# Weight lows of the first token group on VectorE, and the second group's attention steps placed one by one by an account of the engines' time

### What does this kernel compute?

```python
h = rmsnorm(x, g_pre)
q, k, v, ga, qi, ki, wi, bg, cg, hc, gb = split(h @ w_in)          # 2048 -> 7760 columns
iscore = sum_h(relu(qi_h @ ki.T) * wi_h)                            # 16 heads of 64
sel = top_k(where(admissible, iscore, -inf), k)                     # 256 keys a query (132 for streams)
attn = softmax(q @ k[sel].T * scale) @ v[sel]                       # 8 heads, 2 key/value heads, 128 wide
conv = bg * conv3(cg * hc)                                          # depthwise, causal, width 3
y = x + rmsnorm(concat(attn * silu(ga), conv * silu(gb)) @ w_out, g_post)
```

### Which lines change?

1. The weight lows of phase 1 are computed on VectorE by a new `weight_low(o)`, two operands ahead of the product, after the sums of the step. GpSimd starts with the first low of phase 2.
2. At the start ScalarE scales x22 (it did x21 and x12 before), VectorE only x11. The operand lows and sums of the last two blocks move up by a product or so, since lows of weights are threaded between them. `squares` on ScalarE are spread differently.
3. `finish` comes after the step's sum and low, and the last multiply of the gate pair (`gated`) is a step later, so VectorE no longer waits for Silu between them.
4. `timetable()` for phases 2 and 3 is replaced: `LINE` holds all steps but the rounds in one order, `SELECTED` all rounds, now one round a step. `placement()` walks through the slots with a running time for TensorE, ScalarE and VectorE and prices for each step. A step is placed when, by that account, it is ready no later than TensorE gets there; rounds are put in wherever VectorE is not more than about 2 us behind.

```diff
+def slot_work(slot):
+    n, s = divmod(slot, SLOTS)
+    act = 1.1 if s in (0, 4) else 0
...
+def placement():
+    placed, done, at = {}, {}, {}
+    pe = act = dve = now = 0.0
+    turn, picks = 0, 0
+    SLOT, HOP, LAND, SLACK = 1.37, 0.15, 4.5, 2.0
...
+    def round_time(step):
+        w = KEYS_S if step[1] == "s" else P * (step[1] + 1)
+        return 0.45 + 0.00208 * w + (1.0 if step == round_steps(step[1])[-1] else 0)
...
+        elif kind in ("IK", "KK", "VV"):
+            w = 512 if step[1] == "A" else 1024
+            act = max(act, now) + 0.2 + w * 0.00085
+            dve = max(dve, act + HOP) + (0.2 + w * 0.00105) * 1.5
...
+    def rounds_until(time, slot):
+        nonlocal picks
+        while picks < len(SELECTED):
+            step = SELECTED[picks]
+            opened = ("ISCS",) if step[1] == "s" else ("HEAD", step[1], IH // 2 - 1)
+            if opened not in done or dve + round_time(step) > time:
+                return
+            run(step)
+            placed.setdefault(slot, []).append(step)
+            picks += 1
+
+    for slot in range(SLOTS * NP + 2, SLOTS * (OUT_B - 1)):
+        busy_act, busy_dve = slot_work(slot)
+        pe += SLOT
+        act, dve = max(act, pe) + busy_act if busy_act else act, max(dve, pe) + busy_dve if busy_dve else dve
+        now = pe
+        while turn < len(LINE):
+            step = LINE[turn]
+            if slot < spilled_at(step) + 3 or ready(step) > pe + 0.1 or pe - now > 3.5:
+                break
+            rounds_until(pe + {"HEAD": 1.2, "PT": 1.3, "S": 0.5, "ZZ": 0.75}.get(step[0], 0) + SLACK, slot)
+            run(step)
+            placed.setdefault(slot, []).append(step)
+            turn += 1
+        rounds_until(pe + SLOT + SLACK, slot)
...
-            for o in range(OPS):
+            pool.wait_ge(sem_w_lo, OPS_A)
+            for o in range(OPS_A, OPS):
                 split_low(o)
...
+            def weight_low(o):
+                if o >= OPS_A:
+                    return
+                dve.wait_ge(sem_w_hi, o + 1)
+                r = o % RING
+                low(w_lo[:, r], weight_source(o), w_hi[:, r]).then_inc(sem_w_lo, 1)
...
             for p in range(NPAIR):
                 for i in range(PAIR_OPS):
+                    o = FIRST_OPS + PAIR_OPS * p + i
...
-                    if (p and i) or i + 3 >= 4:
-                        sums_ahead(FIRST_OPS + PAIR_OPS * p + i + 3)
+                    if o > FIRST_OPS:
+                        sums_ahead(o + 3)
+                    weight_low(o + 2)
...
+                    if p and i == (1 if p == 1 else 0):
+                        dve.wait_ge(sem_cmb, 8 * p)
+                        finish(p - 1)
+                    if p and i == 1 and TILES[pair_tiles(p - 1)[0]][1] == "bg":
+                        gated(p - 1)
+                    if p and i == 2 and TILES[pair_tiles(p - 1)[0]][1] == "cg":
                         taps("A", TILES[pair_tiles(p - 1)[0]][2])
```

More of the change, by code:

```diff
@@ L249, in pieces, with index_steps @@
     return k, n // k
[L253 to L261, removed]
+TAIL = SLOTS * NT
+def index_steps(b):
+    out = [("QI", b, 0)]
     for hp in range(IH // 2):
-        out += [(("HEAD", b, hp), (2 * (n + 60) / 960 * W["head"] + 0.3) / us)]
+        out += [("HEAD", b, hp)]
@@ L277, in softmax_steps @@
-def softmax_steps(group, us):
-    out = []
-    blocks = range(4) if group == "A" else range(4, 8)
[L280 to L294, removed]
+    return [("QS",)] + [step for b in range(NB) for step in (("IKS", b), ("HS", b, 0), ("HS", b, 1), ("SEL", b))] + [("ISCS",)]
@@ L295, in softmax_steps @@
+def softmax_steps(group, kv):
+    blocks = range(4) if group == "A" else range(4, 8)
+    out = [("KK", group, kv), ("QQ", blocks[0], kv), ("VV", group, kv)]
+    for b in blocks:
+        out += [("S", b, kv, h) for h in range(4)] + [("NRM", b, kv), ("PT", b, kv, 0)]
+        if b != blocks[-1]:
+            out += [("QQ", b + 1, kv)]
+        out += [("PT", b, kv, j) for j in range(1, b + 1)] + [("ZZ", b, kv)]
     return out
 def stream_softmax_steps():
-    out = [(("QQS",), 1), (("KS", 0), 3)]
+    out = [("QQS",), ("KS", 0)]
@@ new lines, with spilled_at @@
+SELECTED = [step for b in BLOCKS for step in round_steps(b)]
+SPILLED_BY = {"IK": ("kiwi", 0), "QI": ("qi", 7), "QS": ("qi", 7), "KK": ("k", 1), "VV": ("v", 1), "QQS": ("ga", 7),
+              "FIN": ("o", KT - 1)}
+def spilled_at(step):
+    kind = step[0]
+    source = ("ga", 3 + 4 * step[2]) if kind == "QQ" else SPILLED_BY.get(kind)
+    if source is None:
+        return 0
+    group = step[1] if kind in ("IK", "KK", "VV") else group_of(step[1]) if kind in ("QI", "QQ") else "A"
+    return SLOTS * (tile_number(group, *source) + 1) + 5
@@ L362, in timetable @@
+def timetable():
+    side = placement()
+    late = SLOTS * (OUT_B + 1)
+    for i, step in enumerate([("RMS", "A")] + [("FIN", i) for i in range(4)]):
+        side.setdefault(late + 3 * (i > 0) + 16 * max(i - 1, 0), []).append(step)
     side[TAIL] = [("RMS", "B")] + [("FIN", i) for i in range(4, 9)]
     return side
-TAIL = SLOTS * NT
 SIDE = timetable()
@@ L2158, in _ @@
             for c in range(4):
[L2159 removed]
+                scaled(c)
             for c in range(4):
                 operand_low("x11", c)
[L2162 to L2163 removed]
+            weight_low(0)
             for c in range(4):
```

294 lines of the change are left out of this document (183 added, 111 removed).

### What did one profiled run look like?

The page is one execution under the profiler, slowest core; times in us unless marked ns, Lnnn a source line. Parts: engine busy times, 40 slices in busy tenths (PEclk is TensorE's granted clock), DMA queues, the critical chain, the costliest instruction groups (busy, mean ns, idle before and its releaser), DMA issues.

```text
span 2389.9 us, 29558 instructions
## 1 busy us (share of the span) xinstructions
PE 2174.2 (91%) x11309; PEld 1887.4 (79%) x11309; DVE 1564.3 (65%) x2123; ACT 830.7 (35%) x1194; POOL 1032.1 (43%) x414
## 2 busy tenths in 40 slices
PE   5799999989999989898998788998999999999996
PEld 5699999889989977686766666776778878888885
DVE  8687677787777878876666778898764154343102
ACT  6433333233333344233423344333333243333121
POOL 4467876667666753232211222233332433233331
PEclk9899999999999999999998999999999999999998
DMA  5432322222222344443653232123221353257333
GB/s 203 152 136 104 124 97 77 85 77 101 79 82 85 137 142 137 105 133 110 153 161 109 91 111 89 55 96 118 101 93 54 131 183 112 84 194 268 134 122 123
DMA packets 167676, 283.56 MB, mean 119 GB/s; under 512 B 43376, under 2 KB 97648, under 8 KB 166768
## 3 DMA queue, kind: packets, MB, share of 16 engines
q1 hardware_dynamic: 167536, 281.67, 35.9%
HBM read 240.05 MB, written 41.56 MB: 118 GB/s over the span
## 4 chain that ended last, share of the span: by engine, by line
PE 53%; DVE 30%; issue 6%; POOL 6%; DMA 3%; ACT 3%; SPq 0%; DVEq 0%; ACTq 0%
PE ps L1186 19%; PE ps L1219 17%; PE ps L1119 9%; POOL w_lo L1072 6%; DVE isc L2019 4%; DVE top L2018 4%; PE ps L1240 4%; DVE w_sum L1743 2%; PE ps L1287 2%; DVE w_raw L1745 2%; DVE isc L2005 2%; DVE conv L1893 2%; PE ps L1092 2%; DMA w_raw<-in_w_in 1%; ACT w_hi L1386 1%
## 5 line engine op out<-in xcount | busy, mean ns | idle before, releaser
L1072 POOL TENSOR_TENSOR w_lo<-w_raw,w_hi 128x1024 fp32r<-128x1024 f32 x338 | 870.9, 2585 | 1238.4 <-ACT w_hi L1386 1238.4
L1119 PE MATMUL ps<-xop,w_hi 128*128 128x320 f32 x3424 | 769.6, 314 | 83.4 <-POOL w_lo L1072 77.8
L1119 PEld LDWEIGHTS ps<-xop,w_hi 128*128 128x128 f32 x3424 | 580.4, 191 | 94.9 <-issue 63.0
L1186 PE MATMUL ps<-act_parts,w_hi 128*128 128x512 f32 x1952 | 636.9, 408 | 5.1 <-POOL w_lo L1072 4.4
L1386 ACT ACTIVATE w_hi<-w_raw 128x1024 fp32r<-128x1024 f32 x338 | 356.3, 1057 | 658.8 <-PE ps L1219 189.5
L1119 PE MATMUL ps<-xop,w_lo 128*128 128x320 f32 x1712 | 534.0, 312 | 0.0
L1186 PEld LDWEIGHTS ps<-act_parts,w_hi 128*128 128x128 f32 x1952 | 373.5, 194 | 92.6 <-issue 8.4
L1186 PE MATMUL ps<-act_parts,w_lo 128*128 128x512 f32 x976 | 392.9, 403 | 0.0
L1219 PE MATMUL ps<-w_hi,act_parts 128*128 128x512 f32 x1024 | 336.0, 397 | 1.6 <-ACTq L1520 1.6
L1119 PEld LDWEIGHTS ps<-xop,w_lo 128*128 128x128 f32 x1712 | 327.0, 191 | 0.0
L1219 PEld LDWEIGHTS ps<-w_hi,act_parts 128*128 128x128 f32 x1024 | 192.8, 188 | 48.3 <-ACTq L1520 2.1
(11 more groups left out here) (191 smaller groups left out, 2268.6 us busy)
## 6 DMA issues: line engine op xcount, KB each, us to landing
w_raw<-in_w_in SPq DMA_DIRECT2D x244, 512.0 KB, 4.6
w_raw<-in_w_out SPq DMA_DIRECT2D x64, 512.0 KB, 4.7
conv<-in_x_prompt SPq DMA_DIRECT2D x16, 512.0 KB, 4.9
conv<-z_mix SPq DMA_DIRECT2D x32, 256.0 KB, 4.1
qraw<-z_qi SPq DMA_DIRECT2D x24, 256.0 KB, 4.4
x<-in_x_a SPq DMA_DIRECT2D x8, 640.0 KB, 9.6
out<-o_nat SPq DMA_DIRECT2D x10, 512.0 KB, 3.2
qraw<-z_q SPq DMA_DIRECT2D x16, 256.0 KB, 3.3
```

Of the source, the lines that this page charges most:

```text
L1072: nc.gpsimd.tensor_tensor(w_lo[:, r], weight_source(h), w_hi[:, r].bitcast(F32), ALU.subtract).then_inc(sem_w_lo, 1)
L1119: last = nc.tensor.matmul(ps[:, bank, 0:HALF_A], wt[:, o % RING, k], xop[:, u, part, k], start=(start and k == 0 and wt is w_hi and part = ...
L1186: last = nc.tensor.matmul(ps[:, bank, 0:T_B], wt[:, r, k % 8], a[:, k], start=(k == 0 and wt is w_hi and a is act_hi), stop=(k == KT - 1 a ...
```

### How long did it take before?

| | us |
|---|---|
| median of 3 runs | 2393.53 |
| lowest and highest | 2391.69, 2395.5 |
| the profiled execution, its own time | 2391.7 |
| its span, first to last instruction | 2389.9 |
| TensorE busy | 2174.2 |
| VectorE busy | 1564.3 |
| GpSimd busy | 1032.1 |
| ScalarE busy | 830.7 |

### What was expected?

TensorE, busy 91% of the span, was taken as the bound, with its idle time and half clock before 1916 us winnable. Gains 48 + 8 + 13 + 118 = 187 us gave 2206 us; range 2170 to 2295, some 0.8.

### Did it help?

Run time went down by 8.2%.

| | before | after |
|---|---|---|
| median (lowest, highest) of 4 runs, us | 2393.66 (2391.69, 2395.5) | 2199.13 (2193.75, 2201.13) |
| the profiled execution, its span | 2391.7, 2389.9 | 2199.37, 2197.5 |
| half clock of TensorE inside the second group and the output projection | 99.8 us | 13.7 us |

The ratio is 0.9184 with a 95% interval of 0.9166 to 0.9202: 194.5 us less at the medians. The forecast was 2206 us.

The account below looks back on a forecast made before the run.

Parts of the forecast that it names:

- Start, 13 us: Start to 120 us: earlier first products, shorter diagonal wait and part of the half clock gain 13 us, bounds 0 and 20.
- the diagonals come 2.5 us late instead of 8.3: At the start, adding up VectorE's new list: TensorE's wait for the root diagonals shrinks from 8.34 us to 2.5.
- Eight rounds, 48 us: First group's conv and gate rounds: with lows on VectorE, 6.0 us lost in each of eight rounds goes, 48 us.
- The order inside a pair matters as much: First group: VectorE's order within a pair counts like moving the lows; the new order leaves about 2 us to spare.
- Last pair, 8 us: First group's end, 797 to 880 us: net gain 8 us, after charging 5 us of waits for second-group token preparation.
- Clock, 39 us: Second group: all but a quarter of TensorE's half-clock loss of up to 52 us goes, a 39 us gain.
- Cost nothing: Output stage: some 21 us of block 6 and 7's softmax moves past 1916 us at no cost.
- SP's order stays as safe as it is: Second group: mask, key and query loads move with their steps, so the DMA issue order on SP becomes no riskier.
- Waits replaced: Second group: VectorE's meetings with GpSimd lows eat the 2.0 us slack, losing half the gain; 2265 us, chance 0.23.
- Slower: First group: slow sums are VectorE's own or ScalarE's highs stay late, so lows cost 2.25 us; 2520 us, chance 0.05.
- No gain in the second group: TensorE waits as before in other places, only the first group's 69 us come; 2324 us, chance 0.07.
- more than forecast: Second group reaches its bound of 885 us and the start is smooth; 2165 us, chance 0.09.

Follow-up runs that it names:

- places_start: Changed kernel with nine places instead of six for output-projection operands, and two weight loads moved ahead of the last token rows: 2189.4 us, ratio 0.9132.
- low_twice: Changed kernel with each first-group weight low computed twice on VectorE from the second pair on: 2342.8 us, ratio 0.9773.

### Why was the prediction right, and where its steps were not?

**First group, 69 us forecast, 67.7 measured.** TensorE's products in the order in which both kernels run them, numbered from 0 (start, us):

| product | before | after | gained |
|---|---|---|---|
| 8 | 69.5 | 64.9 | 4.6 |
| 17 | 116.5 | 107.9 | 8.6 |
| 80, before the first conv pair's effect | 344.6 | 334.8 | 9.8 |
| 199, after eight rounds | 810.8 | 753.7 | 57.1 |
| first product of the second group | 879.6 | 811.9 | 67.7 |

- *Start, 13 us:* the mechanism held, the size was off: 8.6 to 9.8. Product 8 came at 64.9, as forecast ("near 65"), and the root diagonals came 0.4 us late. The step that was wrong is "the diagonals come 2.5 us late instead of 8.3" as the only wait left: it looked at VectorE's list alone. SyncE's list held the next stop, 5.2 us, which is gone in places_start.
- *Eight rounds, 48 us:* 57.1 - 9.8 = 47.3. Lows at 1.22 us and a pace of 49.3 us were as forecast. "The order inside a pair matters as much" was wrong: the old order costs nothing. VectorE's loads were some 0.4 us too small per pair (18.9 us busy in a plain pair against 18.4, 43.0 in a gate and a conv pair together against 42.4), too little to matter below 24.6.
- *Last pair, 8 us:* 67.7 - 57.1 = 10.6, with one wait of 2.5 us left in it. Its seven products take 27.6 us, 3.0 over the pace, where 5 had been charged.

**Second group and output projection, 118 us forecast, 124.3 measured.** Idle time forecast to shrink by 79 us: in the earlier trace rows the two stretches idle 98.6 and 1.6, now 10.9 and 10.2, 79.1 less. Clock, 39 us: the half clock shrank by 86.1 us, worth up to half of that, 43. The split over the stretches was not as forecast. "Cost nothing", said of the work that moves into the output stage, was wrong: with it came 8.6 us of idle time, most of it the stop at the border, and the 13.7 us of half clock that begin in it. "SP's order stays as safe as it is" is the step that was wrong, for the mask of block 7 now stands on SyncE ahead of the output operands. That the sum still fits is in part luck. The second group's stretch became 159.2 us shorter instead of 118, and the output stage 34.9 us longer instead of keeping its length. At 876.8 us the stretch is under the named floor of 885, which had left out that 21 us of work leave it. The named sign of error "idle time in the output stage over 10 us" did come, at 10.2 us.

**The rivals.** *Waits replaced* failed: waits for divisions 1.5 us in all, though the longest division is 2653 ns. Its reason, that a meeting eats the slack, is real but small: 102 more operations on GpSimd cost 38 us. The 123 that stay in this stretch may cost about as much, which no run shows, but they stood there before the change too. For the rival most of VectorE's work would have had to meet GpSimd, and selection rounds, scores and the transposes' lows did not lengthen. The Trainium skill (SBUF - State Buffer, section "SBUF: two separate sides") says who takes part: only a VectorE operation in a 2-port mode, or with two SBUF inputs against a GpSimd operation that reads SBUF, takes the shared pair. The rows of both GpSimd experiments agree (a low 1.22 against 1.86 and 2.24 us; `pt_lo<-ps` 692 against 691 ns). The prediction had used the half of that rule that says that a loser blocks, and not the half that says who takes part. *Slower* failed as argued: the long sums were GpSimd's doing. low_twice shows what VectorE's time for a low of about 2.3 us would have cost: 144 us, where the rival had reckoned more because it slowed the sums as well. *No gain in the second group* and *more than forecast* did not come.

The forecast's reason for the second group was half of the truth. It read the stop at 1643 us as two selection rounds in front of a division. Single rounds are worth 25 to 44 us; the place of the division, with the rest of the table as it was, nothing. The other 80 us came with the rest of the placement. That they are the account's doing, each step where VectorE, ScalarE and the banks can follow, is argued and not shown.

### What carries over to other kernels?

- Before work is shared out between VectorE and GpSimd, add up per stage the time of the operations that meet (on VectorE those that lengthened here: sums, lows and multiplies of two SBUF inputs, divisions and taps in SBUF, but not selection rounds nor anything with an input in PSUM; on GpSimd all its subtractions) and compare the sum with the bound engine's pace. An idle GpSimd can be worth more than its help (140 operations beside a loaded VectorE cost 167 us); where VectorE works mostly from PSUM or on selection, it costs less (102 operations, 38 us).
- A wait that a trace names may go away only if the engine that made it gets time at that place. Moving the one operation ahead moved the wait to the next here. So cost the queue, not the entry.
- After moving steps, read the queue of the DMA issuer at the borders between stages: one store that waits for a late result holds every later load.

### What did the runs show of the hardware that was not expected?

- GpSimd and VectorE lengthen each other, both ways: GpSimd's subtraction of 128x1024 went from 2.43 to 2.95 us beside VectorE's lows, whose mean went from 1.22 to 1.86 and 2.24. The time for a plain pair, 30.9 us, was about the sum of the meeting operations, 32.0.
- Two operations of 1.22 us on VectorE start 1.13 us apart here too, as in the earlier trace rows, lows included, so a sum over starts and one over durations differ by 7%:

```profile
499.63 1.22 DVE L1883 TENSOR_TENSOR w_raw<-w_raw 128x1024 f32<-128x1024 f32 x1
500.76 1.22 DVE L1849 TENSOR_TENSOR w_lo<-w_raw,w_hi 128x1024 fp32r<-128x1024 f32 x1
501.90 1.27 DVE L1987 TENSOR_TENSOR ev<-ev,ps 128x320 f32<-128x320 f32 x3
```
- The selection rounds, half of VectorE's time between 900 and 1600 us (301.5 of 570.5), work on SBUF alone and did not lengthen either with GpSimd twice as busy: over the same 209 maxima the shortest, median and longest take 549, 828 and 1230 ns, and 548, 828 and 1229 with the added operations.
